# The context's first mixer moved beside the sequence's experts, with a gather ring of 10 slots

## The diff under test

Layer 0's mixer keeps the sequence's two tiles and, of the context, only keys and values. The context's normed input is set aside, and its q, attention, gates, convolution, pooling and output become a side program of all five engines in `peer00`, between its slots 16 and 500, with weight loads of its own. The set-aside data lie in `big`, so the ring of every expert stage shrinks from 16 slots to 10. Attention transposes q and k where they lie, with no copies on GpSimd first. The context's keys are normed without the rotation (it was by cosine 1 and sine 0). Most weight tables are stored by column chunk, so that one load reads 16 KB in a row for each partition (rows of 2 KB before).

```diff
-RING, LAG = 16, 2
+RING, LAG = 10, 2
...
+    def columns(self, name, l, c):
+        return self.d[name][l, c].rearrange("p (k n) -> p k n", n=BANK)
...
     def layer0_pe(self, pe):
-        self.linear_pe(pe, "qkv0", self.lhs, [0, 1, 2, 3], 6, self.act)
-        pe.wait_ge(self.act, "qkv0", "out", 5, 3)
-        self.conv_pe(pe, 0, 2 * SEQ)
+        self.linear_pe(pe, "q0", self.lhs, [0, 1], 2, self.act)
+        pe.wait_ge(self.act, "q0", "out", 1, 1)
+        self.linear_pe(pe, "kv0", self.lhs, [0, 1, 2, 3], 4, self.act, flip=1)
+        pe.wait_ge(self.act, "kv0", "out", 3, 3)
+        self.conv_pe(pe, 0, SEQ)
         pe.wait_ge(self.dve, "conv", 0, "out", KC - 1)
-        self.gated_pe(pe, 0, 2, [0, 1, 2, 3], "conv")
+        self.gated_pe(pe, 0, 2, [0, 1], "conv")
...
-        self.pool_pe(pe, 0, 2, True)
+        self.pool_pe(pe, 0, 1, True)
...
-        self.mix_pe(pe, 0, [0, 1, 2, 3])
+        self.mix_pe(pe, 0, [0, 1])
...
+    def side_linear_pe(self, pe, name, stage, chunks, lhs, slots=(0, 1), first=0, n_all=None):
+        n_all = n_all or 2 * chunks
+        for c in range(chunks):
+            s = slots[c % 2]
+            for i in range(2):
+                n = first + 2 * c + i
+                for k in range(KC):
+                    if k % 2 == 0:
+                        yield self.slot(name, stage, (n + k / KC) / n_all)
+                    if k == 0:
+                        pe.wait_ge(self.w_in[s], "w", name, stage, c)
+                        bank = self.side_take(pe, name, stage, n)
+                    ins = pe.e.matmul(self.ps[:, bank, :], lhs(k, i), self.wk(s)[:, k, :], start=k == 0, stop=k == KC - 1)
+                pe.inc(ins, name, stage, c, i)
...
+    def ctx_begin(self):
+        act, dve = self.act, self.dve
+        self.beside_call["ctx"] = "peer00"
+        self.side_plan("ctx", [("q", 27, [act] * 4), ("att", 64, [act] * 24), ("gate0", 27, [act] * 4), ("conv", 82, [act, dve, dve] * 8),
+                               ("gate2", 54, [act, act, dve, dve] * 2), ("pool", 27, [act] * 4), ("rest", 3, []), ("band", 8, [act] * 8),
+                               ("gate1", 36, [act, act, dve, dve] * 2), ("rest2", 4, []), ("turn", 6, [act] * 4), ("rest3", 3, []),
+                               ("mix", 27, [dve] * 4)], 16, 500)
+
+    def ctx_sp(self, sp):
...
+        self.side_linear_sp(sp, name, "q", 2, lambda c: self.w_cols(0, c * BANK), (0, 0))
+        self.load_w(sp, 0, [(self.wk(0), self.w_cols(0, GATE_OFF))], (name, "gate0", "gate", 0, 1), name, "gate0", "gate", 0)
...
+        self.side_conv_sp(sp, name, 0, "conv")
+        self.side_gated_sp(sp, name, 0, "gate2", 2, "conv")
...
+        self.side_linear_sp(sp, name, "mix", 2, lambda c: self.columns("w_out", 0, c))
...
+    def ctx_pe(self, pe):
+        name, v = "ctx", self.ctx_views()
+        lhs = lambda k, i: v["xT"][:, k, i * P:(i + 1) * P]
+        yield self.slot(name, "q", 0)
+        pe.wait_ge(self.act, "ctx xT")
+        yield from self.side_linear_pe(pe, name, "q", 2, lhs, (0, 0))
+        yield from self.ctx_att_pe(pe)
+        yield from self.side_gated_pe(pe, name, "gate0", None, lhs, None)
+        yield from self.side_conv_pe(pe, name, "conv", lambda k: v["xT"][:, k, :])
+        yield from self.side_gated_pe(pe, name, "gate2", "conv", lhs, v["convT"], (self.dve, name, "conv", "all"))
+        yield from self.side_linear_pe(pe, name, "pool", 2, lhs)
...
+        yield from self.side_linear_pe(pe, name, "mix", 2, lhs)
...
-        alone(self.peer_pe(pe, 0, 0))
+        together(self.peer_pe(pe, 0, 0), [(0, 1, self.ctx_pe(pe.beside()))])
```

More of the change, by code:

```diff
@@ L406, in conv_sp @@
             view = self.w[s][:, 0:3 * D].rearrange("p (k g n) -> p k g n", k=KC, g=3)
[L407 removed]
+            self.load_w(sp, s, [(view, self.conv_cols(l, c))],
                         ("conv", l, "mm", c, 1), "conv", l, c)
@@ L598, in att_sp @@
         self.gain_in.inc(sp.e.dma_start(self.small[:, 128:256], self.d["attn_norm_g"][l:l + 1, :].broadcast_to((P, P))), "attn gain", l)
[L600 to L607, removed]
     def att_pe(self, pe, l):
-        units = self.att_units(l)
+        units = self.att_units()
         nu = len(units)
@@ L663, in att_pe @@
                 pe.wait_ge(self.dve, *key, "a", n)
-                for j in range(len(units[n][2])):
+                for j in range(4):
                     ins = pe.e.transpose(self.ps[:, b, j * P:(j + 1) * P], st["a"][:, j * P:(j + 1) * P], self.ident[:, :])
@@ L1125, in ahead_dve, with side_plan @@
             dve.inc(dve.x.tensor_tensor(self.tmp2[:, 2, SEQ:2 * SEQ], y, place[1], ALU.mult), "ahead", "convolved", turn)
+    def side_plan(self, name, stages, first, last):
+        total = sum(time for _, time, _ in stages)
+        plan, at, n = {"emptied": []}, first, 0
+        for stage, time, by in stages:
+            length = (last - first) * time / total
+            plan[stage] = (at, length, n)
+            plan["emptied"] += by
+            at, n = at + length, n + len(by)
+        self.plans[name] = plan
@@ new lines, in slot, with side_bank, side_take @@
+    def slot(self, name, stage, share, lag=0):
+        at, length, _ = self.plans[name][stage]
+        return at + share * length + lag
+    def side_bank(self, name, stage, n):
+        return 5 + (self.plans[name][stage][2] + n) % 3
+    def side_take(self, pe, name, stage, n):
+        use = self.plans[name][stage][2] + n
+        if use >= 3:
+            pe.wait_ge(self.plans[name]["emptied"][use - 3], name, "empty", use - 3)
+        else:
+            pe.wait_ge(self.act, self.beside_call[name], "q out", 15)
+        return 5 + use % 3
@@ new lines, in side_empty, with side_linear_sp @@
+    def side_empty(self, lane, ins, name, stage, n):
+        lane.inc(ins, name, "empty", self.plans[name][stage][2] + n)
+    def side_linear_sp(self, sp, name, stage, chunks, source, slots=(0, 1)):
+        for c in range(chunks):
+            s = slots[c % 2]
+            self.load_w(sp, s, [(self.wk(s), source(c))], (name, stage, c, 1), name, stage, c)
+    def side_linear_pe(self, pe, name, stage, chunks, lhs, slots=(0, 1), first=0, n_all=None):
+        n_all = n_all or 2 * chunks
+        for c in range(chunks):
+            s = slots[c % 2]
+            for i in range(2):
[8 more added lines that the diff above has]
+                pe.inc(ins, name, stage, c, i)
@@ new lines, in side_copied_act, with side_gated_sp @@
+    def side_copied_act(self, act, name, stage, chunks, dst, n_all=None):
+        for c in range(chunks):
+            for i in range(2):
+                n = 2 * c + i
+                yield self.slot(name, stage, (n + 1) / (n_all or 2 * chunks), 1)
+                act.wait_ge(self.pe, name, stage, c, i)
+                self.side_empty(act, act.e.copy(dst(c, i), self.ps[:, self.side_bank(name, stage, n), :]), name, stage, n)
+    def side_gated_sp(self, sp, name, l, stage, branch, product):
+        for c in range(2):
+            s = 1 if product else c
+            self.load_w(sp, s, [(self.wk(s), self.w_cols(l, GATE_OFF + branch * D + c * BANK))], (name, stage, "gate", c, 1), name, stage, "gate", c)
+            if product == "conv":
+                self.load_w(sp, 0, [(self.wk(0), self.columns("conv_out_w", l, c))], (name, stage, "product", c, 1), name, stage, "product", c)
+            elif product == "pool" and not c:
+                pw = self.w[0][:, 0:8 * 256].rearrange("p (g k n) -> p g k n", g=4, k=2)
+                self.load_w(sp, 0, [(pw, self.d["pool_w"][l].rearrange("p (g k n) -> p g k n", g=4, k=2))], (name, stage, "product", 1, 1),
+                            name, stage, "product", 0)
@@ new lines, in side_gated_pe @@
+    def side_gated_pe(self, pe, name, stage, product, lhs, turned, ready=None):
+        parts = 2 if product else 1
+        for c in range(2):
+            s = 1 if product else c
+            for i in range(2):
+                n = 2 * parts * c + i
+                for k in range(KC):
+                    if k % 2 == 0:
+                        yield self.slot(name, stage, (n + k / KC) / (4 * parts))
+                    if k == 0:
+                        pe.wait_ge(self.w_in[s], "w", name, stage, "gate", c)
+                        bank = self.side_take(pe, name, stage, n)
+                    ins = pe.e.matmul(self.ps[:, bank, :], lhs(k, i), self.wk(s)[:, k, :], start=k == 0, stop=k == KC - 1)
+                pe.inc(ins, name, stage, "gate", c, i)
+            for i in range(2 if product else 0):
+                n = 4 * c + 2 + i
+                if n == 2:
+                    yield self.slot(name, stage, n / 8)
+                    pe.wait_ge(*ready)
+                if product == "conv":
+                    for k in range(KC):
+                        if k % 2 == 0:
+                            yield self.slot(name, stage, (n + k / KC) / 8)
+                        if k == 0:
+                            pe.wait_ge(self.w_in[0], "w", name, stage, "product", c)
```

(197 more changed lines are left out.)

350 lines of the change are left out of this document (251 added, 99 removed).

## The program it belongs to

```python
def first_block(x, ctx, ...):
    h, hc = x, ctx
    for l in range(2):
        last = l == 1
        ...                              # xn, cn: normed and modulated h, hc
        pc = cn @ wl                     # last: keys and values alone
        p = xn @ wl
        o = attention(q, cat(k, kc), cat(v, vc), lam)
        mix = mixer_output(o, p, ...)
        if not last:
            oc = diff_attn_core(qc, kc, vc, lam)
            mix_c = mixer_output(oc, pc, ...)
            hc = hc + mod_c[2] * mix_c
        h = h + mod[:, 2] * mix
        h = h + mod[:, 5] * peer_ffn(xn2, peer_wq[l], peer_keys[l], peer_u[l], peer_v[l])
        if not last:
            hc = hc + mod_c[5] * peer_ffn(cn2, ...)
    return h

def mixer_output(o, p, ...):
    attn = attn_out_norm(o, attn_g, lam_init)
    pool = pool_branch(p[..., POOL_OFF:CIN_OFF], pool_w, pool_scale)
    conv = conv_branch(h, b_gate, c_gate, conv_w, conv_out_w)
    g = jax.nn.sigmoid(p[..., GATE_OFF:]).reshape(b, l, N_BRANCH, D_MODEL)
    return (g[:, :, 0] * attn + g[:, :, 1] * pool + g[:, :, 2] * conv) @ w_out

def peer_ffn(x, ...):                    # per token: 8 heads x 16 experts
    ...                                  # eidx, gate: from two top-16 and a top-16 of their sums
    hid = gelu(einsum('td,thkd->thk', xc, u_emb[eidx]))
    return einsum('thk,thkd->td', gate * hid, v_emb[eidx])
```

## Where the time went without the edit

| what | value |
|---|---|
| median of 3 runs | 4435.79 us |
| the profiled execution, its span | 4427.62 us, 4426.3 us |
| PE, DVE, POOL, ACT busy | 72%, 47%, 35%, 8% |
| DMA read, mean rate | 1078.79 MB, 245 GB/s |
| layer 0's mixer, first to last long PE piece in the chain of waits | 239 to 1104 us |
| `peer00`, `peer01`, `peer10`: first gather to the end, from the chain of waits | 1205 to 1865, 1983 to 2719, 3217 to 3879 us |
| `peer01` with its side program, 1985 to 2719 us | DMA share 1.02, 397 GB/s |
| modulation (24 weight loads of 2 MB), in the same chain | 4 to 206 us, mostly 7.8 to 9.2 us of DMA and then 7.04 us of PE by turns |

### Its profile

One profiled execution on the slowest core, in us unless ns is written; L12 is line 12 of the kernel. 1 busy time (PEld: TensorE's weight loads), 2 busy tenths in 40 slices (PEclk: granted clock), 3 DMA queues, 4 the chain that ended last, 5 costly groups with the idle time before them and its releaser, 6 DMA issues.

```text
span 4426.3 us, 27427 instructions
## 1 busy us (share of the span) xinstructions
PE 3207.8 (72%) x9730; PEld 1283.3 (29%) x9730; DVE 2058.4 (47%) x4391; ACT 357.3 (8%) x865; POOL 1560.5 (35%) x1640
## 2 busy tenths in 40 slices
PE   7789998869546666575777776867746566697786
PEld 1144444544511111152222222334501111144343
DVE  0100520372477777347667663334377777322132
ACT  0010000240000000010000000012000000011111
POOL 0000100000267777526666663010167777600000
PEclk9999999989777777888888888988867877898898
DMA  7722222011499999959999998312489999951322
GB/s 256 255 91 63 71 76 81 21 62 60 177 378 409 409 402 406 365 197 391 403 404 399 397 400 319 114 64 95 177 338 409 409 405 408 383 175 60 118 79 95
DMA packets 394465, 1087.05 MB, mean 246 GB/s; under 512 B 29612, under 2 KB 85932, under 8 KB 393296
## 3 DMA queue, kind: packets, MB, share of 16 engines
q0 software_dynamic: 221184, 805.40, 46.0%
q1 hardware_dynamic: 169816, 274.65, 18.0%
q10 hardware_dynamic: 3328, 5.24, 0.3%
HBM read 1078.79 MB, written 6.40 MB: 245 GB/s over the span
## 4 chain that ended last, share of the span: by engine, by line
PE 40%; DMA 30%; DVE 12%; POOL 11%; issue 5%; ACT 1%; SPq 1%; DVEq 0%; ACTq 0%; POOLq 0%
PE ps L225 18%; DMA big<-in_u,xT 14%; POOL big L1412 11%; DMA big<-in_v,xT 10%; PE ps L481 6%; PE ps L419 4%; DVE big L1382 3%; PE ps L1242 3%; PE ps L1187 3%; DMA w<-in_w_in 2%; DMA w<-in_w_mod 2%; PE ps L493 2%; DMA w<-in_peer_wq 1%; DVE small L735 1%; PE ps L235 1%
## 5 line engine op out<-in xcount | busy, mean ns | idle before, releaser
L1242 PE MATMUL ps<-big,bc 128*32 128x512 f32 x3072 | 1072.2, 793 | 564.0 <-DMA big<-in_v,xT 562.8
L1382 DVE CUSTOM_DVE_ANT_0 big<-big,ps 128x1024 f32<-128x1024 f32 x768 | 934.9, 1219 | 500.2 <-DMA big<-in_u,xT 498.2
L1412 POOL DMA_INDIRECT big<-in_u,xT x768 | 724.8, 944 | 495.8 <-issue 177.2
L1412 POOL DMA_INDIRECT big<-in_v,xT x768 | 729.2, 949 | 348.8 <-issue 195.5
L225 PE MATMUL ps<-w,xT 128*128 128x512 f32 x1600 | 697.1, 598 | 30.9 <-DMA w<-in_w_in 25.5
L1242 PEld LDWEIGHTS ps<-big,bc 128*32 128x32 f32 x3072 | 166.9, 124 | 1389.3 <-DMA big<-in_v,xT 1168.1
L225 PEld LDWEIGHTS ps<-w,xT 128*128 128x128 f32 x1600 | 306.0, 192 | 417.0 <-issue 405.7
L481 PE MATMUL ps<-w,xT 128*128 128x512 f32 x576 | 260.0, 613 | 54.9 <-DMA w<-in_w_in 53.8
L263 POOL TENSOR_TENSOR small<-small 128x2 f32<-128x2 f32 x11 | 7.8, 707 | 577.1 <-DVE small L277 577.1
L370 POOL TENSOR_TENSOR small<-small 128x32 f32<-128x32 f32 x8 | 43.3, 5416 | 463.8 <-DVE small L360 463.8
L225 PE MATMUL ps<-w,small 128*2 128x512 f32 x384 | 172.2, 605 | 33.7 <-DMA w<-in_w_mod 32.9
(11 more groups left out here) (215 smaller groups left out, 2680.3 us busy)
## 6 DMA issues: line engine op xcount, KB each, us to landing
w<-in_w_in SPq DMA_DIRECT2D x48, 2048.0 KB, 8.6
w<-in_w_mod SPq DMA_DIRECT2D x24, 2048.0 KB, 7.9
w<-in_w_in SPq DMA_DIRECT2D x48, 512.0 KB, 6.8
w<-in_peer_wq SPq DMA_DIRECT2D x12, 2048.0 KB, 11.7
w<-in_w_out SPq DMA_DIRECT2D x8, 2048.0 KB, 7.9
big<-in_u,xT POOLq DMA_INDIRECT x768, 9.6
big<-in_v,xT POOLq DMA_INDIRECT x768, 9.6
bc<-mods SPq DMA_DIRECT2D x20, 512.0 KB, 6.7
```

The lines of the kernel that those rows point to most:

```text
L1242: ins = pe.e.matmul(self.ps[32 * j:32 * j + 32, 2 + half, :], p["diag"][part % 2][:, 256 * j + 32 * m:256 * j + 32 * m + 32], p["ring"][:, ...
L1382: dve.inc(dve.e.tensor_tensor_reduce(out=row, in0=row, in1=p["xc"], scale=1.0, scalar=0.0, op0=ALU.mult, op1=ALU.add, accum_out=p["hid"][t ...
L1412: ins = pool.e.indirect_dma_start(p["ring"][:, slot, :], None, table, bass.IndirectOffsetOnAxis(index, 0))
```

## A guess before measuring

Layer 0's mixer was taken as bound by TensorE, the expert stages by DMA, full at 394 GB/s. Sum: 4436 - 365 + 344 + 370 + 280 = 5065, put at 5040 us for possibly quicker landings, range 4850 to 5180.

## Measured

Slower: a run takes 11.4% more time than it did.

The changed kernel takes 4940.99 us (median of 8 runs, 4927.21 to 4951.27), the kernel before 4433.68 us in the same comparison: ratio 1.1143, 95% interval 1.1126 to 1.116. The profiled execution's span is 4931.1 us against 4426.3. The forecast was 5040 us, with a range of 4850 to 5180.

A forecast was written before the change was run, and what follows sets the result against it.

The forecast's parts named there:

- The mechanism: Expert stages, ring of 10: a group's first v blocks the gather ten places on; every eight gathers become an unhidden loop.
- The loop's size: Expert stages: 16.3 us for eight gathers, where they now take 10.3; 56 such groups a stage, +336 us.
- the last expert stage: peer10, the sequence's experts of layer 1: 344 us longer.
- the stage's end: End of each expert stage: about 8 us more, beside the 336 us of its 56 groups.
- peer01: Context's experts of layer 0: about 280 us longer, as its side program's 28 MB of weights would fit into idle DMA time.
- peer00: Sequence's experts of layer 0: some 370 us longer, with the context's matmuls and replies in front of sums.
- Layer 0: Layer 0's mixer, before the expert stages: some 325 us less, with the modulation perhaps 25 more.
- The matmul terms: Layer 0's mixer: gate and convolution matmuls lose 84 and 82 us, those of L225 84 us.
- the modulation: Modulation, ahead of layer 0's first projection: perhaps 25 us less by longer reads.
- The rest of the path: Path outside layer 0, the modulation and the expert stages: 15 us less.
- The strongest way to the other side: Expert stages: ten slots keep DMA full, only the context's weights cost, about 105 us; kernel about 4176 us; faster 0.08.

## Looking back

### Why the prediction was right, and where its terms were off

**The main cause.** The kernel became 507 us slower because the ring of gather slots shrank from 16 to 10 while v and u gathers go by turns and the v slots are summed and freed four at a time. The ring of 10 alone, put into the old kernel, costs 753 us (4432.04 to 5184.88). With ten slots kept in the changed kernel and only the order of the gathers changed to four v, then four u, the time falls by 683 us, from 4941 to 4258, below the 4432 of the kernel before. Both together settle it: the cost is neither the number of slots alone nor the side program, but slots held by a group of four v that spreads over eight places. The ring's cost is larger than the 507 us because the rest of the change took time away.

**The mechanism, as forecast.** The prediction said that the first v of a group blocks the gather ten places on until the fourth has landed and is summed, that GpSimd then issues a batch, and that the next group waits for a gather in the middle of it: an unhidden loop of issues, one landing and one sum. The trace of the changed kernel shows that loop piece by piece (a gap of 0.26, four gathers at 1.24, a landing of 5.85, a gap of 0.04, a sum of 3.64: 14.75 us), GpSimd's waits on sums grew from 23.4 to 251.7 us in the last expert stage, and the DMA engines' share fell from full to 0.79. With a ring of 12 in the old kernel the loop should lose two issues and come to 12.4 us; it measured 12.45.

**The loop's size was the term that was off.** It was put at 16.3 us for eight gathers (five issues, a landing of 6.2, the sum); it is 15.1 (844.3 us for 56 groups). I counted five issues and then a landing, but a landing in these rows is counted from the start of its own gather instruction, so the fifth issue was in it already. 16.3 - 1.24 = 15.1 is what was measured. Over 56 groups this is 67 us a stage: the last expert stage was forecast to grow by 344 us and grew by 262.7. The other 14 us are the pace before, 10.4 us and not 10.3 for eight gathers, and the stage's end, which gave some 3 us of the 8 forecast.

**peer01 (the context's experts), with its side program: forecast +280, measured +241.** A side program is work of another stage that runs in between. The reasoning was that layer 1's projections, which filled DMA time before, would fit into the new idle time. It held in part: with 16 slots this stage took 86 us more than the one without a side program (786 and 700), with the ring of 10 alone in the old kernel still 36 us more (1008 and 972). The loop's size makes the forecast 67 us too long; about 28 us of side program that did not fit stand against it.

**peer00 (the sequence's experts of layer 0), with the context's mixer: forecast +370, measured +347.** The ring makes 272 us of it (706.4 to 978.8 with the ring of 10 alone), the side program about 75 (978.8 to 1053.4), where I had given it some 26. The overestimate of the loop hid that underestimate, so that the sum came out nearer than its terms is partly luck. When the loop is gone, the same side program costs more, not less: 872.5 us against 712.3 in the two kernels with gathers in fours, 160 us. The context's 42 MB of weights at 394 GB/s would be about 105 us of it. The rest goes with waits on the sums: GpSimd waits 156.6 us on them in this stage and 38.5 in the same stage without the side program. That the side matmuls in front of the sums make those waits was not tried apart.

**Layer 0: forecast 350 us earlier with the modulation, measured 317 us.** The matmul terms were right (83, 79 and 76 us for 84, 84 and 82). The largest miss is the modulation: it gave some 8 us of the 25 hoped for, as the first projection of layer 0 starts at 231.4 us and not at 239.3. In it a weight load of 2 MB with 16 KB rows lands in 7.4 us in the median, with 2 KB rows in 7.9. Another 10 us are the convolution's vector work. Its matmuls shrank to 89 us, but the stage took 99, from 370.6 to 469.7 us, where before it took no more than its matmuls (165.1 us in one piece). VectorE norms a tile's heads between each two chunks, and for the sequence's tiles that did not get shorter. The chain of waits leaves TensorE for it, twice through the 5.42 us power on GpSimd:

```profile
370.64 21.00 PE ps L449 x96
...
396.47 2.30 DVE small L359
...
399.05 5.42 POOL small L389
404.50 2.30 DVE big L362
...
426.12 5.42 POOL small L389
...
445.96 23.70 PE ps L449 x96
```

The rest of the path, layer 1's mixer above all, was forecast 15 us shorter and became 29 us shorter.

**The strongest way to the other side** was that ten slots keep the DMA engines full, with about 4176 us. They can: in fours they do in the last two stages, and the kernel is at 4258. With v and u by turns they do not. So the number of slots was the wrong thing to ask about by itself; what decides is how long one slot is held.

**The granted clock follows the pace, and then adds to the loop.** In the last stage it fell from 0.77 to 0.62. That follows the slower pace: the ring of 10 alone shows 0.60, the same ring in fours 0.80 in the changed kernel and 0.78 in the old one. But the loop holds one sum, and a sum depends on the clock. In the changed kernel the stretch of such a sum, after TensorE had mostly waited for landings, has a granted clock of 0.50, the level of 1.2 GHz; in the old kernel with ten slots and fours a stretch with as many matmul records has 1.00:

```profile
4058.20:4061.70 3.50, 3.50 (x11) 0.67 (x12) 2.50 (x7) 0.00 (x0) 0.00 (x0) 0.50 0.84 335
3311.00:3312.90 1.90, 1.90 (x11) 0.47 (x10) 0.66 (x1) 0.00 (x0) 1.26 (x2) 1.00 1.04 414
```

The Trainium skill, "TensorE: Matmul & The Clock Gate", section "What's actually happening", says that an idle array goes back to 1.2 GHz; the trace agrees, with that 0.50.

A sum of 3.64 us in the loop would take 1.9 us at the higher level. So, as an estimate, the low clock is some 1.7 of the loop's 15.1 us. Without it the loop would be 13.4 us, still well above the 10.4 of the kernel before, and up to 95 of the 262.7 us that the last stage grew are the clock's. That is an upper bound, because the kernel before had sums of 3.64 us too; a matmul record of its sums took 853 ns in the mean of the last stage, and 972 ns in the changed kernel. No run changed the order of the gathers and held the clock, so the two shares were not tried apart. The same holds for what the order in fours gave back.

**A fixed landing.** The Trainium skill, "DMA: Bandwidth & Descriptors", section "Anatomy of one DMA", gives a DMA from GpSimd about 2.0 us plus its bytes at 436 GB/s. By that, as an estimate, 512 KB would take 3.2 us, and the loop would be about 2.6 us shorter. The trace differs: with few gathers in flight the landing of a 512 KB indirect gather is 4.0 us at the least and 6.2 in the median, from the start of an instruction that itself takes 0.94 us. Counted from the end of that instruction, the least is near the estimate and the median is not. The measured 5.85 to 6.2 us goes into the sum.

### What to carry to other kernels

When buffers are freed in groups, count the places from the first member of a group to its last and add them to what must be in flight: a ring of R slots whose groups spread over S places leaves, by that count, only about R - S in flight when a group's last member has landed. Here 16 - 8 filled the DMA engines and 12 - 8 and 10 - 8 did not (shares of 1.01, 0.94 and 0.79 in the last stage); issuing the members of a group next to each other (S = 4), 10 - 4, gave 745 of the 753 us back with the same ten slots. Before shrinking a ring to win memory, write down the loop from release to release (issues, landing, work, semaphore gap) from rows of the trace and compare it with the pace of what is now the limit; here it was 8% too long at 10 slots and, once a landing was counted from the start of its own gather, within 1% at 12. And work moved beside a stage costs less while that stage idles (75 us here) than when it is tuned (160 us), so it is to be priced against the tuned stage.

### What the runs showed that I had not expected

In the chains of waits above GpSimd's gathers go out one per 1.24 us (0.94 us of instruction and 0.30 us of gap), while the DMA engines need about 1.29 us for one; the issue is within 4% of being the limit itself. So, by these two numbers, after a stall of GpSimd the queue can hardly be refilled faster than it drains. The landings fit that, though nothing was run on it alone: 6.2 us in the median with ten slots by turns, 9.2 us with the ring of 16.
